# Loading weights of a two-layer hybrid trunk into more on-chip homes, with the constants in parts

### What is the reference?

```python
for l in range(DEPTH):                                   # DEPTH = 2, D = 1024
    sh1, sc1, g1, sh2, sc2, g2 = modulation(cond, P['w_mod'][l], P['b_mod'][l])   # silu(cond) @ (1024 x 6144)
    h = rmsnorm(x, P['norm1_w'][l]) * (1 + sc1) + sh1
    u_att, u_rw, u_ssd = split_cols(h @ P['w_in'][l], [ATT_COLS, RW_COLS, SSD_COLS])
    ...  # windowed attention, RWKV-7 mixing and Mamba-2 scan (convolution over three tokens first)
    o = jnp.concatenate([o_att.reshape(b, L, ATT_W), o_rw.astype(x.dtype), o_ssd.astype(x.dtype)], -1)
    x = x + g1 * (o @ P['w_out'][l])
    h = rmsnorm(x, P['norm2_w'][l]) * (1 + sc2) + sh2
    x = x + g2 * moe(h, P['router_w'], P['router_bias'], P['exp_gate'][l], P['exp_up'][l], P['exp_down'][l])
    # 16 experts, two per token: silu(h @ gate) * (h @ up) @ down, D_FF = 256
```

### Which lines change?

The modulation and input items 2 to 6 of the stream go to the five arena homes, the items of each layer's chunk at "gate" to two homes in `u`. Expert items get one more home, in the part of the constants that only the mixers read; for the second layer that part is reloaded, and the engines wait for it in the input projection. The constants come in two transfers, a small one of what the norms and the modulation need (391 columns, at the third item), the rest at the eleventh item. The expert homes in `u` wait for another event, and the early expert loads are put in another order.

```diff
--- before.py
+++ after.py
@@ -198,11 +198,15 @@
     ("dtb", 1), ("alog", 1), ("dskip", 2), ("nw", 2), ("lora", 512), ("kc", 128), ("vc", 128),
     ("srw", 256), ("sssd", 256)])
 CONST_COLS, CONST_N = columns([
-    ("head", 128), ("ident", 128), ("rot", 128),
-    ("inv", 192), ("ident64", 64), ("rw0", 128), ("rw1", 128), ("nd0", 64), ("nd1", 64), ("before", 128),
-    ("places", 64), ("ssd0", 128), ("ssd1", 128), ("ident_swapped", 128), ("ssd1_swapped", 128), ("ssd0_swapped", 128), ("restart64", W), ("cos", 256), ("sin", 256), ("restart", W), ("rank16", 16), ("rank4", 4),
-    ("router", 256), ("rbias", 16), ("ones", 128), ("block", MORE), ("slot", GATHERED * SLOT), ("bmod0", 48), ("bmod1", 48),
-    ("n1_0", 8), ("n1_1", 8), ("n2_0", 8), ("n2_1", 8), ("eps", 1), ("eps_kk", 1), ("eps_gn", 1)])
+    ("ones", 128), ("ident", 128), ("bmod0", 48), ("bmod1", 48),
+    ("n1_0", 8), ("n1_1", 8), ("n2_0", 8), ("n2_1", 8), ("eps", 1), ("eps_kk", 1), ("eps_gn", 1),
+    ("ident64", 64), ("before", 128), ("router", 256), ("rbias", 16), ("rank16", 16), ("rank4", 4),
+    ("block", MORE), ("slot", GATHERED * SLOT),
+    ("head", 128), ("rot", 128), ("inv", 192), ("rw0", 128), ("rw1", 128), ("nd0", 64), ("nd1", 64),
+    ("places", 64), ("ssd0", 128), ("ssd1", 128), ("ident_swapped", 128), ("ssd1_swapped", 128), ("ssd0_swapped", 128),
+    ("restart64", W), ("cos", 256), ("sin", 256), ("restart", W)])
+MIXER_CONSTS = CONST_COLS["head"][0]
+NORM_CONSTS = CONST_COLS["eps_gn"][1]
 
 
 
@@ -429,12 +433,15 @@
 KEPT = 2
 U_HOMES, ARENA_HOMES = 3, 5
 HOMES = [("ring", i) for i in range(SLOTS)] + [("u", i) for i in range(U_HOMES)] \
-    + [("arena", i) for i in range(ARENA_HOMES)] + [("sq", 0), ("hT", 0)]
+    + [("arena", i) for i in range(ARENA_HOMES)] + [("sq", 0), ("hT", 0), ("consts", 0)]
 
 
 
 MORE_HOMES = [HOMES.index(x) for x in (("u", 0), ("u", 1), ("u", 2), ("arena", 0), ("arena", 1), ("arena", 2))]
 CLEAR = 3
+
+
+GATE_CHUNKS = [chunk for l in range(DEPTH) for chunk in MOD_SCHEDULE[l, "gate"]]
 
 
 def homes_of(stream, plan):
@@ -466,6 +473,10 @@
                     key=used)
         elif kind == "fixed" and where[2] == MOD_ITEMS + IN_ITEMS:
             i = HOMES.index(("hT", 0))
+        elif key[0] == "mod" and key[1:] in GATE_CHUNKS:
+            i = HOMES.index(("u", where[2] % 2))
+        elif 2 <= n < 2 + ARENA_HOMES:
+            i = HOMES.index(("arena", n - 2))
         else:
             i = extra[0] if extra else min(range(len(HOMES) if wide else KEPT if lent else SLOTS), key=used)
         if kind == "expert" and not wide:
@@ -485,10 +496,10 @@
         after = []
         nxt = stream[n + 1][0] if n + 1 < len(stream) else None
         if where[0] == "fixed" and where[2] == MOD_ITEMS + IN_ITEMS + OUT_ITEMS - 1:
-            l, after = where[1], ["u", "arena"]
+            l, after = where[1], ["u", "arena", "consts"]
         if nxt is not None and nxt[0] == "expert" and where[0] == "fixed":
             l, after = nxt[1], after + ["sq", "hT"]
-        loads += [m for m in sorted(early) if after and stream[m][0][1] == l and HOMES[home[m]][0] in after]
+        loads += [m for m in sorted(early, key=lambda m: (HOMES[home[m]][0] in ("sq", "hT"), m)) if after and stream[m][0][1] == l and HOMES[home[m]][0] in after]
     def free_at(n):
 
         if before[n] is not None:
@@ -679,7 +690,7 @@
         at_o = [o_flat, 0, KT * W]
         h_tm = carve(at_o, TILES, D)
         home_at = [ring[:, i * ITEM:(i + 1) * ITEM] for i in range(SLOTS)] + u_homes + arena_homes \
-            + [sq_flat[:, 0:ITEM], hT_flat[:, 0:ITEM]]
+            + [sq_flat[:, 0:ITEM], hT_flat[:, 0:ITEM], consts[:, MIXER_CONSTS:MIXER_CONSTS + ITEM]]
         mo2 = [u_flat, 0, U_TILES * (W + 2)]
         y1 = carve(mo2, TILES, D)
         y2 = carve(mo2, TILES, D)
@@ -787,7 +798,9 @@
                 eng.nop().then_inc(psum_read[consumer], n)
 
         item_ready = [sem(f"weights_ready_{name}{i}") for name, i in HOMES]
+        norm_consts_loaded = sem("norm_consts_loaded")
         consts_loaded = sem("consts_loaded")
+        mixer_consts_loaded = sem("mixer_consts_loaded")
         cond_loaded = sem("cond_loaded")
         x_loaded = sem("x_loaded")
         small_loaded = sem("small_loaded")
@@ -894,11 +907,15 @@
                 name, i = HOMES[home[n]]
                 if name == "hT" and stream[n][0][0] == "fixed":
                     filled(sp, "yS", l, CHUNKS - 1)
+                elif name == "u" and stream[n][0][0] == "fixed":
+                    filled(sp, "y", l, CHUNKS - 1, 1)
+                elif name == "arena" and stream[n][0][0] == "fixed":
+                    return
                 elif item_before[n] is not None:
                     filled(sp, *stream[item_before[n]][1])
                 elif name == "u":
-                    sp.wait_ge(gated_sq_ready, l + 1)
-                elif name == "arena" or name == "ring" and n >= SLOTS:
+                    filled(sp, "yms", l)
+                elif name in ("arena", "consts") or name == "ring" and n >= SLOTS + ARENA_HOMES:
                     sp.wait_ge(mix_ready, l + 1)
                 elif name == "sq":
                     filled(sp, "ms", l, 2, 1)
@@ -932,10 +949,10 @@
                 where = stream[n][0]
                 kind, l = where[:2]
                 if m == 2:
-                    sp.dma_start(consts[:, :], a["consts"][:, :]).then_inc(consts_loaded, 16)
+                    sp.dma_start(consts[:, 0:NORM_CONSTS], a["consts"][:, 0:NORM_CONSTS]).then_inc(norm_consts_loaded, 16)
                     sp.dma_start(xT, shaped(a["x"][:, :], KT, W)).then_inc(x_loaded, 16)
-                if m == 8:
-                    filled(sp, "mod", 0, 2)
+                if m == 10:
+                    sp.dma_start(consts[:, NORM_CONSTS:], a["consts"][:, NORM_CONSTS:]).then_inc(consts_loaded, 16)
                 if m == 9:
                     sp.dma_start(small[:, :], a["small"][0]).then_inc(small_loaded, 16)
                 if kind == "expert":
@@ -948,6 +965,11 @@
                     elif j == 0 and b == EXPERTS:
                         load_more(l, b, blocks_used(sp, l))
                 else:
+                    if where == ("fixed", 1, MOD_ITEMS + 2):
+                        last = [p for p, (x, _) in enumerate(stream) if x[:2] == ("expert", 0) and HOMES[home[p]][0] == "consts"][-1]
+                        filled(sp, *stream[last][1])
+                        sp.dma_start(consts[:, MIXER_CONSTS:MIXER_CONSTS + ITEM],
+                                     a["consts"][:, MIXER_CONSTS:MIXER_CONSTS + ITEM]).then_inc(mixer_consts_loaded, 16)
                     load_item(stage_of(n), n, a["weights"][l * LAYER_ITEMS + where[2]])
 
             for t, (lo, hi) in enumerate(TILE_COLUMNS):
@@ -1066,14 +1088,15 @@
             def keep_warm(bank, n):
 
                 for _ in range(n):
-                    mm(bank[:, 0:W], C("head"), C("restart"))
+                    mm(bank[:, 0:W], C("ones"), consts[:, 0:W])
 
             def first_mean_square(l):
 
                 bank = open_bank(pe, "ms", l, 1)
                 if l == 0:
-                    pe.wait_ge(consts_loaded, 16)
-                    keep_warm(bank, 6)
+                    pe.wait_ge(norm_consts_loaded, 16)
+                    for _ in range(6):
+                        mm(bank[:, 0:W], C("ones"), consts[:, 0:W])
                 for t, (lo, hi) in enumerate(TILE_COLUMNS if l else [(0, W)]):
                     for k in range(KT):
                         if l == 0 or k == 0:
@@ -1135,6 +1158,10 @@
                     else:
                         project(item, (c % 2) * KT * P, hT, KT, bank[:, 0:W], P,
                                 KT * 3 * l if c == 0 else None).then_inc(psum_filled, 1)
+                    if l + c == 0:
+                        pe.wait_ge(consts_loaded, 16)
+                    elif c == 0:
+                        pe.wait_ge(mixer_consts_loaded, 16)
                     for step in AFTER_U.get(c, ()):
                         after_u(l, step)
 
@@ -1823,7 +1850,7 @@
                         f(sq[:, :, lo:hi], xT[:, :, lo:hi], ACT.Square).then_inc(xsq_ready, KT - 2 if t == 2 else 1)
                     fill(l - 1, "tail")
                 else:
-                    act.wait_ge(consts_loaded, 16)
+                    act.wait_ge(norm_consts_loaded, 16)
                     act.wait_ge(x_loaded, 16)
                     for k in range(KT):
                         f(sq[:, k, :], xT[:, k, :], ACT.Square).then_inc(xsq_ready, 1)
@@ -1855,6 +1882,10 @@
 
             def in_projection(l):
                 for c in range(U_TILES):
+                    if l + c == 0:
+                        act.wait_ge(consts_loaded, 16)
+                    elif c == 0:
+                        act.wait_ge(mixer_consts_loaded, 16)
                     if c % 2:
                         bank = filled(act, "u", l, c)
                         tile = U_ORDER[c]
@@ -2862,7 +2893,7 @@
```

(6 more changed lines are left out.)

### What did one profiled run look like?

The page is one execution under the profiler, slowest core; times in us unless marked ns, Lnnn a source line. Parts: engine busy times, 40 slices in busy tenths (PEclk is TensorE's granted clock), DMA queues, the critical chain, the costliest instruction groups (busy, mean ns, idle before and its releaser), DMA issues. The chain is left out here.

```text
span 1075.4 us, 25701 instructions
## 1 busy us (share of the span) xinstructions
PE 942.4 (88%) x11169; PEld 675.1 (63%) x11169; DVE 484.5 (45%) x1361; ACT 283.5 (26%) x658; POOL 62.0 (6%) x91
## 2 busy tenths in 40 slices
PE   6799998877779989988999999887788998996796
PEld 4455566766658866645755565666676976664455
DVE  1362288667742432211636247865873252311135
ACT  2330317433211511110133031733311151111000
POOL 0000000000000030012000000000000003000120
PEclk9899999989989999999999999998998999999899
DMA  9759623422068879999742202342025958999993
GB/s 378 311 154 274 163 92 144 159 81 86 9 236 369 329 241 398 361 377 386 315 186 79 79 5 102 135 158 81 9 86 200 424 200 285 382 370 355 365 418 96
DMA packets 43447, 238.74 MB, mean 222 GB/s; under 512 B 5120, under 2 KB 8192, under 8 KB 19904
## 3 DMA queue, kind: packets, MB, share of 16 engines
q1 hardware_dynamic: 29904, 196.37, 47.5%
q0 software_dynamic: 9584, 34.35, 10.7%
q10 hardware_dynamic: 3840, 6.29, 1.8%
HBM read 210.25 MB, written 26.74 MB: 220 GB/s over the span
## 5 line engine op out<-in xcount | busy, mean ns | idle before, releaser
L1061 PE MATMUL bank<-sb_hT,sb_ring 128*128 128x385 f32 (+1 forms) x640 | 207.8, 494 | 4.4 <-ACT sb_hT L1792 4.4
L1061 PEld LDWEIGHTS bank<-sb_hT,sb_ring 128*128 128x128 f32 (+1 forms) x640 | 116.4, 188 | 90.9 <-issue 11.1
L1792 ACT ACTIVATE sb_u<-bank 128x256 f32<-128x256 f32 (+4 forms) x136 | 57.9, 456 | 240.6 <-PE bank L1061 230.1
L1061 PE MATMUL bank<-sb_arena 64*64 64x64 f32 (+5 forms) x1048 | 100.3, 334 | 6.4 <-DVE sb_arena L2769 1.9
L1061 PE MATMUL bank<-sb_ring,sb_arena 128*64 128x256 f32 (+4 forms) x672 | 91.5, 402 | 14.1 <-PEq L1746 10.4
L1061 PEld LDWEIGHTS bank<-sb_ring,sb_arena 128*64 128x64 f32 (+2 forms) x672 | 56.2, 154 | 42.3 <-issue 35.0
L1061 PEld LDWEIGHTS bank<-sb_arena 128*64 128x64 f32 (+2 forms) x1048 | 56.6, 142 | 33.5 <-issue 20.9
L1061 PE MATMUL bank<-sb_ring,sb_scond 128*32 128x128 f32 x1536 | 53.9, 295 | 22.2 <-DMA sb_ring<-weights 21.7
L2171 DVE SCALAR_TENSOR_TENSOR sb_xT<-bank,sb_mod,sb_xT 128x128 f32<-128x128 f32 x144 | 41.2, 345 | 69.9 <-PE bank L1061 69.7
L1061 PE MATMUL bank<-sb_u,sb_arena 64*64 64x64 f32 (+2 forms) x744 | 59.0, 323 | 12.8 <-ACT sb_arena L1792 5.9
L1061 PE MATMUL bank<-sb_o,sb_ring 128*128 128x257 f32 (+1 forms) x384 | 64.4, 327 | 0.0
(11 more groups left out here) (227 smaller groups left out, 1275.7 us busy)
## 6 DMA issues: line engine op xcount, KB each, us to landing
sb_ring<-weights SPq DMA_DIRECT2D x108, 1024.0 KB, 7.4
sb_arena<-weights SPq DMA_DIRECT2D x37, 1024.0 KB, 18.5
sb_u<-weights SPq DMA_DIRECT2D x18, 1024.0 KB, 10.8
sb_hT<-weights SPq DMA_DIRECT2D x10, 1024.0 KB
sb_sq<-weights SPq DMA_DIRECT2D x8, 1024.0 KB
x_slots<-sb_o POOLq DMA_DIRECT2D x1, 6912.0 KB, 39.6
sb_sq<-x_slots POOLq DMA_DIRECT2D x18, 256.0 KB, 7.6
sb_hT<-x_slots POOLq DMA_DIRECT2D x17, 256.0 KB, 7.5
```

Of the source, the lines that this page charges most:

```text
L1061: return nc.tensor.matmul(out, lhsT, rhs, start=start, stop=stop, skip_group_check=True)
L1792: return nc.scalar.activation(out, in_, func, **kw)
```

### What were the times without the change?

| what | value |
| --- | --- |
| time, median of 3 | 1077.43 us |
| the profiled execution's own time | 1077.16 us |
| its span in the profile | 1075.4 us |
| PE busy | 942.4 us (88%) |
| DVE, ACT, POOL busy | 484.5, 283.5, 62.0 us |
| DMA | 238.74 MB, mean 222 GB/s |
| PE waits put down to DMA into the ring | 21.7 us, 10 times |
| transfer of the constants | 1978 KB |
| transfer of `x` | 1540 KB |

### What did the forecast say?

The prediction took the arrival of weights to set TensorE's pace in all three places. Its terms, 5.5 + 8 + 4 - 1 = 16.5 us less, gave about 1061 us, range 1052 to 1070.

### Did it help?

Change in run time: -2.6%.

The changed kernel takes 1048.1 us, the median of 4 runs (1044.4 to 1055.81), against 1078.45 us (1076.86 to 1082.98) for the kernel before in the same comparison: a ratio of 0.9738, 95% interval 0.9699 to 0.9778. That ratio is 28 us less. (The first transfer of the constants has 387 columns, 128 + 128 + 2 x 48 + 4 x 8 + 3, and not the 391 given with the change.)

A forecast was written before the change was run, and what follows sets the result against it.

The forecast's parts named there:

- the three places: The start, the gate in both layers and the expert stages, where the arrival of weights was said to set TensorE's pace.
- The term for the start: Before the first projection: about 5 us from later constants, 1 to 2 us from no ring stops; sum 5.5 us less.
- the terms for the gates and for the expert home: Gates: ring waits of 4.9 and 3.5 us nearly all go, 8 us; expert stages: one more home, 4 us.
- the 1 us that the late constants might cost: After the first projection tile, where the rest of the constants is needed: a cost of about 1 us.
- 1 us for the reload: Between the layers, where the queue waits for the last expert in the constants' home: reloading 1 MB costs 1 us.
- a bound of 5: Expert stages: 1 MB moved into earlier DMA room, 2.6 us in each layer, 5 us at most.
- The way to the other side: Expert stages give back the gate's gain and the reload delays layer 2: about 1078 us; chance of slower 0.03.

### Why was the prediction wrong in size, step by step?

The kernel became 28 us faster (ratio 0.9738, interval 0.9699 to 0.9778) where 16.5 us were forecast. The main cause is that weights come in time where TensorE had waited for them: at the two gates, the chunks of modulation ahead of the output projections (11.6 us when that part alone was made), at the start (5.7 us alone), and through the extra home for expert items (10.8 us by the medians when it was taken away, 12.7 by the ratios). The three sum to 28 to 30 us, so that they hardly overlap. The last of them is two effects, 6 us in the expert stages and 4.4 us at a place in layer 2 that the home reaches only through the order of the ring. The direction and the three places had been named. The term for the start was right, the terms for the gates and for the expert home were too small, and a fourth gain, in the order in which the slots of the ring are used, was counted at nothing.

**The start, forecast at 5.5 us: right in its sum.** With the constants in two transfers and items 2 to 6 in the arena, alone, the kernel took 1071.6 us against 1076.44 (ratio 0.9947, 5.7 us). Between the two profiles the first projection matmul moved from 38.42 to 33.09 us. One small part of that sum was off: the 1 us that the late constants might cost does not show, as no engine of the changed kernel waits for them, so that the rest gave 5.3 us and not 6.5.

**The gates, forecast at 8 us: too small, 11.6 us measured alone (1063.13 us, ratio 0.9892, interval 0.9821 to 0.9964).** The step that failed is that the price of a wait was taken as its length, 4.9 and 3.5 us on the ring, with nothing for the matmuls behind it. Before, the granted clock was 0.80 and 0.65 in the two chunks with the waits and 0.97 and 0.96 in the 50 us behind them, and it is 1.00 in all four now. The same matmuls of a chunk take 2.42 us and not 3.35 or 4.20, and those behind 48.7 us and not 50.3 or 50.8. That is 6.4 us of the 11.6. The idle time itself fell by 5.2 us only and not by the forecast 8, because the ring's waits were partly followed by new ones, 0.6 and 0.7 us on the second item in u and 0.9 and 1.0 us more on the first output item. So the forecast was nearer than its reasons: it had too much for the waits and nothing for the clock. The Trainium skill, "TensorE: Matmul & The Clock Gate", section "HAM oscillation — how this bites in real kernels", describes a kernel in which waits for loads return TensorE to its lower clock, so that the next matmuls start slow. The trace agrees, with the numbers just given.

**The expert home, forecast at 4 us less 1 us for the reload: too small in the expert stages, and the reload costs nothing that shows.** Five of the six profiled kernels without the extra home took 180.1 to 180.4 us in the first expert stage and the sixth, with the constants as a home in place of hT, 181.2; the two with it took 176.2 and 177.5, 3.6 us less on average. In the second stage the averages are 204.2 and 201.6 us, 2.5 us less. That one is less sure, since single kernels spread over 2 us there, and the kernel with the gates alone (202.9) is level with the changed one (202.8). Together that is 6 us, where the forecast had a bound of 5 (an item of 1.05 MB at 381 GB/s, twice, is 5.5) and took 4 of it. The mechanism was the forecast one: with the home 26.3 MB and without it 25.2 MB had come by about 8 us after the first expert's matmuls had begun, when the stretch starts in which the DMA share stays near 1. Taking hT away while keeping the constants as a home brought the expert stage back to 181.2 us, so it is the number of homes that counts and not when that one is free. No engine waits for the reload of 1 MB, and the in-projection of layer 2 takes 135.1 us both with it and in a kernel that has neither home nor reload and whose ring was set by hand so that nothing waits there.

**The ring's turn: the step that was missing, 4.4 us (1.9 to 6.8).** The prediction counted the new home only by its transfer and left out that it moves the items behind it to other slots. A slot of the ring is given to the item whose slot was used longest ago. With one more expert home the last experts' items lie elsewhere, and the last projection items of layer 2 fall into slots 3 and 4; before, they fell into slots 1 and 0, the very two that carry weights while the mixers run, so that the first modulation chunk of the attention stage could load its second item only after the last projection tile. TensorE waited 2.6 us there. The list of all its waits had this among 21.7 us on the ring, but it is in none of the stretches that the prediction was worked out from. With the old slot put back in the changed kernel the wait came back, the part of the stage around it took 22.2 and not 19.4 us, and the kernel 1052.22 us, 4.1 us more, though with intervals that overlap. With the slot changed alone in the kernel before it took 1071.5 against 1077.5 us (ratio 0.9959, interval 0.9937 to 0.9982), which is the surer figure.

**What is not the change.** Between the two profiles 3.1 us more were gained in the first layer from its first projection matmul to the gate. Eight kernels with the same work there took 265.0 to 270.0 us in it, and the kernel with the start alone 270.0. The Trainium skill, "TensorE: Matmul & The Clock Gate", section "What's actually happening", says that how many matmuls run at the lower clock varies from run to run of one kernel. These spans are single profiles of eight kernels, with TensorE busy 240.1 to 243.4 us for the same matmuls; they fit that sentence but do not show it. The sum of the parts, 5.7 + 11.6 + 6 + 4.4 = 27.7 us, needs none of the 3.1. (It adds times of whole kernels and stages of single profiles, so that its nearness to 28 is in part luck.)

**The way to the other side did not happen.** It had the expert stages give back the gates' gain. With the gates alone the expert stages took 180.2 and 202.9 us, against 180.3 and 205.2 before. Their loads follow the gate: the first three expert items for u were issued at 320.29 us there and at 325.43 us before.

### What carries over to other kernels?

Price a wait of TensorE with what follows it. At the two gates 5.2 us less of idle time gave 11.6 us; at the second gate alone it was 1.8 us for 5.7. Where buffers rotate by last use, adding or removing one anywhere shifts which slot every later item gets. Before predicting such a change, list the slots of before and after and look for items whose slot is freed last, and try moving one item by hand, which here gave 4.4 us for two lines. When a stage is bound by its transfers, one more home filled in the quieter time before is worth about its own transfer time: 3.6 and 2.5 us here, for an item of 1.05 MB that takes an estimated 2.75 us at 381 GB/s. And where two kernels differ by 4 us with four runs each, as two did here, their intervals overlap, and a stage of the profile that holds the edit's work has to decide.

### What did the runs show of the hardware that was not expected?

Six of the profiled kernels have the wait of 2.6 to 2.8 us for the ring in layer 2's attention stage, and the granted clock behind it was of two kinds. In four of them (the start alone, the gates alone, no home in the constants, the constants in place of hT) it was 0.57 to 0.60 over the 4 us after the wait; with the start alone 32 matmuls took 1.67 us and not 1.08. The 19.4 us around that place (without the wait, in two kernels) grew to 23.9 to 24.0 us, so that the wait cost 4.5 to 4.6 us. In the other two (the kernel before, and the changed kernel with the ring's turn put back) the same matmuls took 1.08 us at a granted clock of 1.00, and the wait cost 2.9 us. But those two had their clock low at the start of the projection some 120 us earlier, where all the others had it at 1.00; the kernel before and the changed one there:

```profile
545.88:549.88 4.00, 4.00 (x9) 2.08 (x10) 3.96 (x17) 4.00 (x13) 0.00 (x0) 0.68 0.91 383
...
527.51:531.51 4.00, 4.00 (x12) 1.78 (x12) 3.97 (x17) 4.00 (x13) 0.00 (x0) 1.00 0.94 387
```

That cost them 1.5 us, so that the whole stage took 139.4 to 139.8 us in all six, with the slow matmuls in different places. What decides where they fall was not tried.
